# An eight-core hybrid decoder layer: first stage and pooling stage rescheduled, the second half's heads joined and turned early, the last norm in slices

### Which function is being tuned?

```python
D_MODEL = 2048; D_FF = 5632          # x (2, 8192, 2048) f32, p (1, 2, 8192, 256)
h = x
proj = rms_norm(h, g_mix) @ w_in     # 2048 -> 512 (pool) | 3 * 1536 (q, k, v)
u_pool, q, k, v = proj[..., :512], proj[..., 512:2048], proj[..., 2048:3584], proj[..., 3584:]
# pool_mixer: windows 2, 4, 8, 16, one per 128 channels: trailing mean minus the token,
# times a 128x128 matrix per group, times pool_scale
y_pool = pool_mixer(u_pool, pool_w, pool_scale)
# 12 heads of 128: three groups of 4 with dilation 1, 4, 16; each query sees 128 steps back;
# T5 bias, softmax; out * softmax over the 3 groups of log(denominator)
y_attn = dilated_mixture_attention(q, k, v, rel_bias)
h = h + concatenate([y_pool, y_attn]) @ w_out
hn = rms_norm(h, g_ffn)
h = h + (silu(hn @ w_gate) * (hn @ w_up)) @ w_down
gate = sigmoid(rms_norm(h, g_ple) @ w_ple_gate)
h = h + gate * (p @ w_ple_proj)
return rms_norm(h, g_final)
```

### Which lines change?

The first stage: the gain row of the first norm is loaded as one row and spread over 128 partitions by TensorE (`GS`); a fourth x buffer is added; the loads of x and of w_in are ordered anew, and the bias and small constants come later; the first three chunks of the four V products are taken as they come (`VS`), and some steps of block pair 1 move into pair 0. The pooling stage: one copy instead of four out of each `U` result, the windows of 8 and 16 by a running sum (`tensor_tensor_scan`) instead of 3 and 4 shifted adds, two copies instead of four out of `M`, more PSUM banks for it, and other positions for the joining of the first half's heads. The second half: joining and `MT` move from the second two column slices of the first half's gate to the first two; the result goes through a staging tile to DRAM (`mix_d`), and `MP` reads it back with the pooling part. `hn` becomes two tiles (`hp` for 4 and `hr` for 12 of the 16 channel blocks), and each sum of activations becomes two instructions. The w_out products alternate between the token groups. The last block's square sum is taken over 1536 columns first and 512 later, and its last norm and store are in two pieces.

```diff
--- before.py
+++ after.py
...
 
-    p, q = divmod(z, 4)
-    base = 10 * FILL * p
-    return base + (20 - 10 * FILL, 27 - 10 * FILL, 2, 8)[q]
+    p, i = divmod(z, 4)
+    if p == 0:
+        return (-17.0, -15.0, -8.0, -4.2)[i]
+    if p == 1:
+        return (8.6, 16.0, PAIR1 + 9.0, PAIR1 + 4.2 * FILL)[i]
+    return PAIR1 + 10 * FILL * (p - 1) + (20 - 10 * FILL, 27 - 10 * FILL, 2, 8)[i]
...
 def plan_attention():
     at(-60, "CONST")
     at(-59, "TBL", EXPSET)
-    at(-16, "CONST2")
-    at(12, "NBA")
+    at(12, "CONST2")
+    at(34, "NBA")
...
-        at(norm_source(z - 3) - 1.8 if z >= 3 else -50 + z, "X", z)
-        at(tau - 7.5, "SQ", z)
-        at(tau - 5.5, "RS", z)
-        at(tau - 4.8, "NM", z)
+        at(norm_source(xprev(z)) - 1.8 if z >= 4 else -50 + z, "X", z)
+        square = (-24, -20.5, -13.5, -9.5)[z] if z < 4 else tau - 7.5
+        at(square, "SQ", z)
+        at(square + 2, "RS", z)
+        at(square + 2.7, "NM", z)
...
+    for q in range(4):
+        for kk in range(3):
+            at((-1.8 if q == 3 else max((-13.4, -13.3, -6.8)[q], -13.4 + 4 * kk)) + 0.1 * q + 0.1 * kk, "VS", q, kk)
     t = 0
+    for q in range(4):
+        t = fill(t, FILL / 4, "V2", 0, q)
+    for h in range(4):
+        for half in range(2):
+            t = fill(t, FILL / 2, "K2", 0, half, h)
+        if h in (1, 2):
+            t = fill(t + 0.7, FILL, "V2", 1, h + 1)
+    for h in range(4):
+        t = fill(t, FILL / 2, "Q2", 0, h)
...
-    seg.append(("U", t, t + 9 * FILL))
+    seg.append(("U", t, t + 7.8 * FILL))
...
+    turns = [-7.4, -3.95, 2.0, 8.3, 10.9, 14.3, 17.8, 21.2]
+    scales = [-17.0, -12.0, -7.0, -3.0, 7.0] + [x - 4.4 for x in turns[5:]]
     for b in range(8):
-        mix_block(0, b, t - 20 + 4.2 * b)
+        turn, scale = turns[b], scales[b]
+        mix_block(0, b, t + (scale - 8.5 if b < 3 else turns[b - 3] + 0.5), t + scale - 2.2, turn - scale + 2.2)
     return t
...
-        leads = (8.0, 5.0, 4.0, -1.7, 3.0) if s == 0 else (11.2, 9.0, 7.0, 5.4, 3.6)
+        leads = (8.0, 5.0, 4.0, -1.7, 3.0) if s == 0 else (11.2, 9.0, 7.0, 1.0, -1.5)
...
-    for g in range(2):
-        for m in DOWNS:
+    for m in DOWNS:
+        for g in range(2):
             T = fill(T, SIXTEEN, "Z", t, "w", s, g, m)
...
     at(T + 8, "GB", t, 2)
+    for k in range(4 if t == 0 else 0):
+        f = T + 5.5 + 14.6 * k
+        for n in range(2):
+            b = 2 * k + n
+            at(T - 12 + n if k == 0 else f - 8.5 + 3.7 * n, "RL", 1, b)
+            at(f + 0.1 * n, "FC", 1, b)
+            at(f + 1.0 + 0.1 * n, "FE", 1, b)
+            at(f + 1.5 + 4.0 * n, "FD", 1, b)
+            at(f + 2.6 + 4.0 * n, "FS", 1, b)
+            for hf in range(2):
+                at(f + 6.8 + 4.2 * n + 1.2 * hf, "MT", 1, b, hf)
+                at(f + 7.4 + 4.2 * n + 1.2 * hf, "E", ("MT", 1, b, hf))
+            at(f + 10.3 + 4.2 * n, "MB", 1, b)
+        at(f + 0.9, "TBL", EXPSET)
+        at(f + 1.2, "TBL", SIGSET)
     for s in range(2):
         for b in range(8):
...
+    ahead = "02 03 12 13 22 23 32 33 42 52 43 62 53 72 63 73"
+    for pair in (ahead if t == 0 else together).split():
+        b, s = int(pair[0]), int(pair[1])
+        at(T, "LG", t, b, s)
+        at(T + FILL + 0.05, "E", ("LG", t, b, s))
...
-                    mix_block(1, bb, T - 3.0 + 0.2 * n, T + 3.9 + 0.1 * n, 7.9 + 4.7 * n, 3.1 + 5.0 * n)
...
         pooled = [sb(f"pooled{i}", [128, 512], BF16, R + 20736 + 1024 * i) for i in range(4)]
         mo = [sb(f"mo{i}", [128, 8, 128], BF16, R + 24832 + 2048 * i) for i in range(2)]
 
...
-            return hn[:, 8 * hi:8 * hi + 8, 4 * g + 2 * i:4 * g + 2 * i + 2, :]
+        def tokens(k, b, n):
+
+            return hp[:, k, b:b + n, :] if k < 4 else hr[:, b:b + n, k - 4, :]
+
+        def channels(k, nk, b, n):
+
+            if k < 4:
+                return hp[:, k:k + nk, b:b + n, :]
+            return hr[:, b:b + n, k - 4:k - 4 + nk, :].rearrange("p b k n -> p k b n")
+
+        def sum_tokens(out, n, x, y, how):
+
+            for k in range(0, 8, 4):
+                o = channels(k + 8 * out[0], 4, out[1], n) if isinstance(out, tuple) else \
+                    out[:, k:k + 4, :].rearrange("p k (b n) -> p k b n", b=n)
+                inst = nc.vector.tensor_tensor(out=o, in0=channels(k + 8 * x[0], 4, x[1], n),
+                                               in1=channels(k + 8 * y[0], 4, y[1], n), op=how)
+            return inst
 
         def sgq(i):
...
+                    nc.tensor.matmul(psum(s), ones[0:1, :], grow[0:1, 512 * n:512 * n + 512], start=True, stop=True
+                                     ).then_inc(filled.sem, filled.tick(s))
+                elif k == "VS":
+                    _, q, kk = s
+                    if kk == 0:
+                        free(s)
+                    for hf in range(2):
+                        pe.wait_ge(copied(("TR", q, hf)), ("TR", q, hf))
...
+                        lhs = H[:, k_, q * 128:(q + 1) * 128] if q < 2 else xa[:, k_, (q - 2) * 128:(q - 1) * 128]
+                        nc.tensor.matmul(psum(("V2", 0, q)), lhs, slots_n[SLOT[("V", 2, kk)]][:, j, :],
+                                         start=(kk == 0 and j == 0), stop=False)
+                elif k == "TR":
                     _, z, hf = s
                     free(s)
...
                 eng.wait_ge(filled, s)
-                view = uT[c % 2][:, 16:2064].rearrange("p (n m l b r) -> p r b l m n", n=4, m=4, l=8, b=4, r=4)
-                for b in range(4):
-                    inst = put(view[:, r, b], src[:, b * 128:(b + 1) * 128].rearrange("p (l m n) -> p l m n", l=8, m=4))
-                inst.then_inc(done.sem, done.tick(s))
+                view = uT[c % 2][:, 16:2064].rearrange("p (n m x r) -> p r x m n", n=4, m=4, x=32, r=4)
+                put(view[:, r], src.rearrange("p (x m n) -> p x m n", x=32, m=4)
+                    ).then_inc(done.sem, done.tick(s))
...
-                for m in range(4):
-                    sv = src[:, m * 128:(m + 1) * 128].rearrange("p (l b r) -> p r b l", l=8, b=4)
-                    if m < 2:
-                        dst = hn[:, c, 4 * m + n, :]
-                    else:
-                        dst = mo[c % 2][:, 4 * (m - 2) + n, :]
-                    inst = nc.scalar.activation(dst.rearrange("p (r b l) -> p r b l", r=4, b=4), sv, AF.Copy,
-                                                scale=pscale[:, c:c + 1])
+                for half in range(2):
+                    sv = src[:, half * 256:half * 256 + 256].rearrange("p (m x) -> p m x", m=2)
+                    dst = (hp[:, c, :, :] if half == 0 else mo[c % 2][:])[:, n:n + 5:4, :]
+                    inst = nc.scalar.activation(dst, sv, AF.Copy, scale=pscale[:, c:c + 1])
...
+                elif k == "H3":
+                    for s_ in range(3):
+                        act.wait_ge(h_added, ("L", 1, 7, s_))
+                    act.wait_ge(normed, (1, "Y", 5))
+                    nc.scalar.activation(xnb[1][:, 0:1536], h[:, 7, 0:1536], AF.Square, accum_out=sums[:, 0:1]
+                                         ).then_inc(squared.sem, squared.tick("three"))
...
-                    nc.scalar.activation(xnb[b % 2][:], h[:, b, :], AF.Square, accum_out=sums[:, col:col + 1]
+                    cols = slice(1536 if (t, w, b) == (1, "Y", 7) else 0, D)
...
+                    act.wait_ge(mix_out[b % 2], b)
+                    nc.scalar.dma_start(out=hp[:, :, b, :], in_=mix_d[b][:, 0:4, :]).then_inc(pmix_in[b].sem, pmix_in[b].tick(1, 16))
+                    nc.scalar.dma_start(out=hr[:, b, :, :], in_=mix_d[b][:, 4:16, :]).then_inc(pmix_in[b].sem, pmix_in[b].tick(1, 16))
                 elif k == "E":
...
-            out, x, y, how = {1: (A1[:], hq(0, 0), hq(1, 1), ALU.add), 2: (A2[:], hq(1, 0), hq(1, 1), ALU.add),
-                              5: (A5[:], hq(0, 0), hq(0, 1), ALU.add), 6: (hq(1, 0), hq(1, 0), hq(0, 0), ALU.subtract),
-                              7: (hq(0, 1), hq(0, 1), hq(1, 1), ALU.subtract)}[op]
-            nc.vector.tensor_tensor(out=out, in0=x, in1=y, op=how).then_inc(h_summed.sem, h_summed.tick((t, op)))
+            out, x, y, how = {1: (A1, (0, 0), (1, 4), ALU.add), 2: (A2, (0, 4), (1, 4), ALU.add),
+                              5: (A5, (0, 0), (1, 0), ALU.add), 6: ((0, 4), (0, 4), (0, 0), ALU.subtract),
+                              7: ((1, 0), (1, 0), (1, 4), ALU.subtract)}[op]
+            sum_tokens(out, 4, x, y, how).then_inc(h_summed.sem, h_summed.tick((t, op)))
...
             for s in ORDER:
                 k = s[0]
...
+                                                     before, ALU.add, ALU.subtract
+                                                     ).then_inc(summed.sem, summed.tick((c, n, "run")))
+                        dve.wait_ge(summed, (c, n, "run"))
+                        cur, off = T_, 0
+                    for stp in range(c + 1 if c < 2 else 0):
...
+                    if (t, w, b) == (1, "Y", 7):
```

(90 more changed lines are left out.)

243 lines of the change are left out of this document (161 added, 82 removed).

### Where does the old version spend its time?

How to read it: one execution, slowest core, us unless ns; L and a number is a source line. 1 busy time by engine, 2 the same in 40 slices (tenths; PEclk the granted TensorE clock), 3 DMA queues, 4 the chain that set the end, 5 groups by cost and what they waited for, 6 DMA issues and landing times.

```text
span 3047.6 us, 44298 instructions; the slowest of 8 cores (3034.3 to 3047.6 us)
## 1 busy us (share of the span) xinstructions
PE 2945.6 (97%) x18368; PEld 1731.3 (57%) x18368; DVE 1667.8 (55%) x2819; ACT 968.3 (32%) x1924; POOL 199.2 (7%) x378
## 2 busy tenths in 40 slices
PE   5999999999979999999999999989999999999998
PEld 3777755555437448448458444464476475484443
DVE  2454312213565657567667553856666576575545
ACT  3555313323442421221221242505212212212424
POOL 1000000000000000000001010000000000001000
PEclk9999999999999999999999999999999999999999
DMA  9333332222154454554654645764544445546442
GB/s 217 111 108 119 69 71 42 42 51 47 25 171 91 84 88 86 90 83 77 103 85 83 113 90 117 203 163 80 88 84 85 93 73 97 89 85 112 90 97 111
DMA packets 102808, 290.25 MB, mean 95 GB/s; under 512 B 35536, under 2 KB 39248, under 8 KB 95568
## 3 DMA queue, kind: packets, MB, share of 16 engines
q0 software_dynamic: 54368, 196.27, 36.8%
q1 hardware_dynamic: 41712, 83.61, 8.5%
q10 hardware_dynamic: 6528, 7.54, 0.8%
HBM read 459.31 MB, written 24.31 MB: 159 GB/s over the span
## 4 chain that ended last, share of the span: by engine, by line
PE 67%; ACT 3%; DVE 2%; issue 1%; DMA 1%; ACTq 0%; POOL 0%; DVEq 0%
PE bank L1048 33%; PE bank L1089 14%; PE bank L807 12%; PE bank L845 3%; PE bank L788 3%; ACT xnb L1315 1%; PE bank L983 1%; PE bank L1112 1%; DMA ring<-wo 1%; ACT hn L1254 1%; DMA recf<-rec_d 0%; DVE ff L1541 0%; ACT hn L1245 0%; DVE Tp L1809 0%; PE bank L975 0%
## 5 line engine op out<-in xcount | busy, mean ns | idle before, releaser
L788 PE MATMUL bank<-xa,ring 128*128 128x512 bf16 (+1 forms) x2304 | 409.0, 334 | 5.5 <-ACT uT L1219 3.8
L807 PE MATMUL bank<-ring,hn 128*128 128x512 bf16 x1536 | 347.6, 381 | 4.5 <-ACT mo L1234 2.5
L1048 PE MATMUL bank<-A,ring 128*128 128x512 bf16 x1344 | 317.5, 379 | 0.0
L788 PEld LDWEIGHTS bank<-xa,ring 128*128 128x128 bf16 x2304 | 223.2, 98 | 157.9 <-issue 6.8
L1048 PE MATMUL bank<-hn,ring 128*128 128x512 bf16 x1344 | 303.8, 379 | 0.0
L807 PEld LDWEIGHTS bank<-ring,hn 128*128 128x128 bf16 x1536 | 150.0, 98 | 183.0 <-issue 6.6
L1048 PEld LDWEIGHTS bank<-A,ring 128*128 128x128 bf16 x1344 | 131.5, 98 | 158.5
L1048 PEld LDWEIGHTS bank<-hn,ring 128*128 128x128 bf16 x1344 | 131.5, 98 | 158.5
L807 PE MATMUL bank<-ring,xa 128*128 128x512 bf16 x768 | 172.4, 379 | 0.9 <-DVE xa L1146 0.9
L1564 DVE TENSOR_TENSOR h<-bank,h 128x512 f32<-128x512 f32 x224 | 149.4, 682 | 39.5 <-PE bank L845 28.6
L1048 PE MATMUL bank<-A,w1q 128*128 128x512 bf16 x672 | 158.7, 379 | 0.0
(11 more groups left out here) (166 smaller groups left out, 4406.1 us busy)
## 6 DMA issues: line engine op xcount, KB each, us to landing
ring<-wg POOLq DMA_DIRECT2D x88, 512.0 KB, 6.9
ring<-wu POOLq DMA_DIRECT2D x88, 512.0 KB, 7.0
ring<-wd POOLq DMA_DIRECT2D x88, 512.0 KB, 7.1
xb<-xs SPq DMA_DIRECT2D x32, 1024.0 KB, 6.3
ring<-wi POOLq DMA_DIRECT2D x40, 512.0 KB, 13.5
ring<-wo POOLq DMA_DIRECT2D x32, 512.0 KB, 8.4
ring<-wl POOLq DMA_DIRECT2D x32, 512.0 KB, 11.0
out<-yb SPq DMA_DIRECT2D x16, 1024.0 KB, 5.0
```

The source lines that it names most:

```text
L788: inst = nc.tensor.matmul(dst, lhs(k), rhs(k), start=(k == 0), stop=(k == KC - 1))
L807: inst = nc.tensor.matmul(dst, lhs(k), slots_n[SLOT[c]][:, kk, :], start=(n == 0 and kk == 0 and not begun), stop=(n == len(cs) - 1 and kk ...
L1048: inst = nc.tensor.matmul(psum(s), w_[:, kk, :], a_[:, kk, :], start=(m in (4, 3) and kk == 0), stop=(m not in (4, 3) and kk == 7), skip_g ...
```

### How fast was the old version?

| quantity | before |
| --- | --- |
| time, median of 3 (lowest to highest) | 3052.25 us (3050.62 to 3054.13) |
| the profiled execution | 3049.45 us, span of its slowest core 3047.6 us |
| spans of the 8 cores | 3034.3 to 3047.6 us |
| TensorE matmul (PE) busy | 2945.6 us, 97% |
| VectorE (DVE) busy | 1667.8 us, 55% |
| ScalarE (ACT) busy | 968.3 us, 32% |
| moved by DMA | 290.25 MB, mean 95 GB/s |

### What was predicted before the run?

PE was taken to bound the kernel, busy 2945.6 of 3047.6 us, so gains come from its 102.0 us idle; five terms sum to 35 us, taken as 28 for overlap, giving 3024 us, range 3010 to 3041.

### What happened to the run time?

Faster: a run takes 1.3% less time than it did.

| | before | changed |
| --- | --- | --- |
| time | 3052.48 us, median of 4 | 3010.84 and 3013.91 us |
| ratio | 1 | 0.9869, 95% interval 0.9845 to 0.9893: about 3012.4 us, 40.1 us less |
| profiled execution | 3049.45 us | 3010.84 us |
| spans of the 8 cores | 3034.3 to 3047.6 us | 2996.6 to 3009.0 us |
| PE busy, slowest core | 2945.6 us | 2954.5 us |

Two more executions of the changed kernel, at 3218.06 and 3224.61 us, had one die at a granted clock of 0.92 and are left out.

What follows compares the result with a forecast made beforehand.

Steps and rivals of the forecast that it cites:

- start: At the kernel's start, 32.2 us wait for first normed blocks: 1.5 MB less DMA, earlier products and fourth x buffer save 12 us.
- pooling stage: In 800 to 1000 us, PE idle 24.7 us, mostly around pooling and joining of heads: 8 us saved.
- second half's joining: Joining waits of 7.9 us plus 5.8 for first w_out sums: done ahead and read back from DRAM, saves 8 of 13.7.
- alternation: In w_out, alternating the token groups hides most of eight PE waits of 0.7 us, 5.4 in all: 4 us saved.
- end: In the 14.7 us after the last gate product, slices shorten square sum, norm and store by about 3 us.
- Fewer adds on the chain: Around pooling and joining of heads, fewer copies and adds on the chain were to give the 8 us.
- feared loss: In first gate slices, joining and split sums hold ScalarE or VectorE: 32 fills, 1.2 us more each, 38 us, about 3060.

### Why was the prediction right, and where it was not?

Forecast: 28 us less, 3024 us, in a range of 3010 to 3041. Measured: 40.1 us less, 3012.4 us. The argument that PE is the limit and that all must come out of its 102.0 us of idle time held: both SwiGLU stretches kept their 793.9 us, and idle time fell by 47.5 us on the slowest core. But the time lies 2.4 us from the low end of the range, and that it lies inside is in part luck. Of five terms one came out near its size: start 12 us forecast and 3.3 measured, pooling stage 8 and 19.3, second half's joining 8 and about 1, alternation 4 and about 10.4, end 3 and 4.0. The errors went both ways and made up for each other. The discount of 7 us from the sum of 35, for gains that overlap with waits behind them, was not needed.

**The main cause, for which the forecast had no term: the schedule of the pooling stage.** The forecast took 8 us out of 24.7 us of idle time there, for fewer copies and adds; the new positions and banks were not in it. The stage shortened by 19.3 us, counted from the start of the second projection part to the first seven-term w_out product (545.5 to 526.2 us). With the old schedule alone put back (the first half's heads joined every 4.2 us, attention items spread over 9 projections, the pooling products' old positions, three PSUM banks in turn) the kernel took 3027.4 to 3029.2 us, and 16.0 of the 19.3 us came back: 10.8 as idle time of PE, above all waits for ScalarE's copies of the `U` (pooling channel) results, 8.4 us on the slowest core, and for VectorE's pooling, 4.1; the rest is PE busy for longer. The joining of the heads put back by itself lengthened the stage by 6.3 us, the other parts by themselves by 13.5; that was one profiled execution each, on another chip, and the shortest execution with the joining put back took 3011.30 us, so its share is seen in the stage's length and not in the whole time. The window that the forecast had read, 800 to 1000 us, held most of that idle time; a third of it was believed to be within reach.

A part that the forecast did not count is the clock. While PE had gaps, the granted clock fell to 0.50 (1.2 GHz): in the stage it stood there for 10.2 to 23.9 us on the eight cores of the kernel before, for 10.2 to 13.7 with the old schedule put back, and for 0 to 6.8 in the changed kernel. So a filled gap also saves time in the products behind it: PE is idle for 15.8 us less in the stage and busy for 3.5 us less.

**Wrong mechanism in the same term.** "Fewer adds on the chain" was not it: with three and four shifted adds in place of the running sum the kernel took 3010.6 to 3017.9 us, no measurable difference (3010.8 and 3013.9 with it), though VectorE then had 19.3 instead of 10.3 us of work in them. The Trainium skill ("DVE: opcode table, instruction layouts, handler registers and perf-mode slots", section "Datapath and trigger behaviour") states that the built-in scan runs at half throughput; the trace agrees, 1280 ns against 691 for an add of the same 512 columns. Nor did one `U` copy for four save ScalarE time: 64 copies of 128 columns filled 16.8 us, 16 copies of 512 columns filled 16.8 us as well (kernel before, then changed):

```profile
L1219 ACT COPY uT<-bank 128x128 f32<-128x128 f32 x64 | 16.8, 429 | 9.8 <-PE bank L788 7.9 <-PE bank L975 2.0
L1375 ACT COPY uT<-bank 128x512 f32<-128x512 f32 x16 | 16.8, 1048 | 3.4 <-PE bank L918 3.1 <-issue 0.3
```

Only the copies behind the pooling products (`M`) got cheaper, 15.1 us for 32 of 256 columns, where 54 of the old 64 took 17.0 us. In the old order, running sum and merged copies together made the stage 3.3 us shorter (542.2 against 545.5 us), where the forecast had 8 for them; which of them did was not tested.

**Start, over-estimated.** The forecast was 12 us: 7 for 1.5 MB less at the start, the rest for products begun as chunks arrive and a fourth x buffer. The stretch shrank by 3.3 us. The first part was sound: with the 1 MB gain load put back it took 6.0 us longer. The second part brought nothing: without that saving the new first stage took 367.5 us, against 364.8 and 366.9 in two kernels with the old one. PE's idle time in it fell from 35.7 to 21.2 us, that is by 14.5 us, and the forecast's 12 lies near that and far from the time won. Idle time is the wrong measure here, because PE was busy for 11 us more. Of this, 7.2 us are the spreading of the gain row, which PE did not do before; and the early V products, 24 and 24 of them, had a mean of 521 and 462 ns instead of 379, with PE idle between them and the granted clock at 0.50 (1.2 GHz) from 30 to 35 us. And PE, having got ahead, was then less busy than before: it was busy for 42.3 to 45.2 us of 50 to 100 us on the eight cores, against 44.3 to 49.5 before.

**Early joining of the second half, turned into another wait.** The forecast gave it 8 us of 13.7, which was 7.9 of waits for joined heads and 5.8 for the first sums of w_out. But 0.9 of the 7.9 lay in the first half, and the 5.8 went with the alternation (below). The joining and the two activation tiles brought about 1 us beyond that, less than such kernels differ among themselves, and were not undone by themselves. PE's waits for joined heads around the gate fell from 7.0 to 1.7 us, but PE now waits 4.8 us for the heads' way back from DRAM, ahead of the last plain w_out product, from 1957 to 1962 us, where the DMA share is 0.96: the read-back of 384 KB of a block took 14.2 us in the median of four and 28.7 us at most from issue to landing, with 21.6 MB moved from 1900 to 2000 us. The stretch from the first gate product to the second half's first seven-term product took 166.0 us, against 164.7 before.

**Alternation, under-estimated.** Forecast 4 us of 5.4. The kernel before with that alone was faster by a ratio of 0.9963, about 11 us, 10.4 in the two stretches from the first seven-term w_out product to SwiGLU. It hid the eight waits of 0.7 us and, in the second half, also the 5.8 us wait for the first sums, which the forecast had booked under the joining. VectorE's addition that ended this wait came at 2003.62 us in the kernel before and at 2005.42 with the products alternating, so VectorE was no faster; PE had the other token group's products in the meantime. In the changed kernel the alternation was not undone; there the two stretches are 12.7 us shorter than before.

**The end, right in kind.** Forecast 3 us, measured 4.0 (14.4 to 10.4 us): 512 columns instead of 2048 behind the last addition, and a store that starts under the second half of the norm. This is read from the traces; no run undid it.

The feared loss, a PE wait of 1.2 us in each of 32 gate products, 38 us in all, did not show: PE's waits from 1800 to 2050 us are 7.9 us in all, and the stretch from the first gate product is 1.3 us longer.

### What carries over to other kernels?

Where the bound engine waits in many places for a copy that frees a bank, try the order first: alternating two independent groups (10.4 us here) and new places for the side work with another choice of banks (16.0 us) took no new instruction and brought more than the cheaper ones, and a cheaper instruction off the chain is worth nothing (the running sum). A filled gap can be worth more than its length where the clock falls in it. Count a stage by the distance between marks that both kernels have, not by the idle time of the engine in it: at the start, added work and slower early products left 3.3 us won of 14.5 us less idle. And work that is finished early but sent through DRAM in the busiest stretch of DMA comes back late; price the landing there (14.2 to 28.7 us for 384 KB), not in a quiet stretch.

### What did the hardware show?

On the chip of two of the runs, a pair of neighbouring cores ran part of the first stage at a lower granted clock than the rest of its die. In the kernel with only the first half's heads joined at their old places, core 0, then core 2, of the same execution and die:

```profile
100.00:150.00 50.00, 50.00 (x371) 35.72 (x370) 21.28 (x43) 25.87 (x59) 0.00 (x0) 0.81 0.27 90
```

```profile
100.00:150.00 50.00, 49.74 (x455) 39.10 (x456) 22.64 (x47) 28.85 (x63) 0.00 (x0) 1.00 0.34 117
```

Core 1 was at 0.81 as well, core 3 at 1.00. PE is busy all the time and gets 371 products done instead of 455; the first stage takes 384.6 us on core 0, 358.6 on core 2, and as the time is that of the slowest core, the kernel took 3033.86 us. The Trainium skill ("TensorE: Matmul & The Clock Gate", section "Seeing it yourself") states that a peak-current limiter takes the whole die to 13/16 of the clock, 0.8125; the value agrees, but here two of a die's four cores were held and two were not. Shorter stretches of it stand in the changed kernel's profile too: from 1935 to 1949 us cores 6 and 7 were at 0.81, core 4 at 0.99 and core 0 at 1.00.

The gain row's f32 products were slow: four products of 512 columns stand as eight records with a mean of 1072 ns and took 7.2 us together, where a bf16 product of 512 columns shows 379 ns.
